# The step pairs of an expert SwiGLU: both row products and the narrow parts moved forward by one weight half

### Which function is being tuned?

```python
def swiglu(h, w_gu, w_down):
    gu = h @ w_gu
    g, u = jnp.split(gu, 2, axis=-1)
    return (jax.nn.silu(g) * u) @ w_down

def moe_swiglu(h, router_w, w_gu, w_down):
    ...
    for e in range(N_EXPERTS):
        out = out + cw[:, e:e + 1] * swiglu(xf, w_gu[e], w_down[e])
    return out.reshape(B, S, D)
```

### What does the change do?

In each step pair VectorE does `summed` ahead of the low part of half n + 10 instead of behind it, `two_lo` ahead of that of n + 14, and `gated` ahead of that of n + 15. ScalarE does `two_hi` ahead of the high part of half n + 14. Nothing is added or left out.

```diff
@@ ScalarE, pair_of_steps
                     silu(s + 1, at + 8)
-                    hi(cyc, n + 13, n + 14)
+                    hi(cyc, n + 13)
                     two_hi(s, 1)
-                    hi(cyc, n + 15)
+                    hi(cyc, n + 14, n + 15)
@@ VectorE, pair_of_steps
+                    summed(s, v)
                     lo(cyc, n + 10)
-                    summed(s, v)
                     lo(cyc, n + 11)
...
                     lo(cyc, n + 13)
                     if i == 1:
                         add_wide(j, 3)
+                    two_lo(s, 1)
                     lo(cyc, n + 14)
-                    two_lo(s, 1)
+                    gated(s + 1, at + 12)
                     lo(cyc, n + 15)
-                    gated(s + 1, at + 12)
                     lo(cyc, n + 16)
```

### What does the profiler show before the change?

One profiled execution on the slowest core, in us unless ns is written; L12 is line 12 of the kernel. 1 busy time (PEld: TensorE's weight loads), 2 busy tenths in 40 slices (PEclk: granted clock), 3 DMA queues, 4 the chain that ended last, 5 costly groups with the idle time before them and its releaser, 6 DMA issues.

```text
span 1627.3 us, 21698 instructions
## 1 busy us (share of the span) xinstructions
PE 1602.9 (99%) x8042; PEld 1341.4 (82%) x8042; DVE 1324.8 (81%) x1151; ACT 1104.6 (68%) x1070; POOL 165.7 (10%) x357
## 2 busy tenths in 40 slices
PE   9999999999999999999999999999999999999996
PEld 7988888888889888888887888888888888888885
DVE  6567756554465677568999999999999999999998
ACT  5355643543444557536688888888978888887885
POOL 0044440000000344403100000000000000000000
PEclk9999999999999999999999999999999999999999
DMA  9744454555545544554899999999999999999994
GB/s 339 280 169 168 169 181 156 216 184 181 195 171 177 182 155 159 192 183 191 324 421 421 421 414 397 421 408 421 409 400 421 403 421 420 402 421 402 422 420 181
DMA packets 71806, 488.90 MB, mean 300 GB/s; under 512 B 8651, under 2 KB 11932, under 8 KB 13212
## 3 DMA queue, kind: packets, MB, share of 16 engines
q1 hardware_dynamic: 68908, 483.37, 75.4%
q10 hardware_dynamic: 2800, 4.23, 0.7%
HBM read 484.94 MB, written 2.62 MB: 300 GB/s over the span
## 4 chain that ended last, share of the span: by engine, by line
PE 67%; DVE 21%; issue 6%; DMA 3%; ACT 2%; DVEq 0%; ACTq 0%; SPq 0%
PE bank L431 15%; PE bank L433 15%; PE bank L432 15%; DVE w_lo L427 8%; PE bank L2030 4%; PE bank L2031 4%; DVE e_bias L427 3%; DMA w_raw<-expert_slabs 3%; PE bank L1808 3%; PE bank L1810 3%; PE bank L1811 3%; DVE e_uy L427 3%; DVE e_v L424 3%; DVE rows L1544 1%; PE bank L2025 1%
## 5 line engine op out<-in xcount | busy, mean ns | idle before, releaser
L427 DVE TENSOR_TENSOR w_lo<-w_raw,w_hi 128x2048 fp32r<-128x2048 f32 x288 | 655.4, 2285 | 200.9 <-ACT w_hi L418 200.2
L418 ACT ACTIVATE w_hi<-w_raw 128x2048 fp32r<-128x2048 f32 x288 | 550.0, 1919 | 360.2 <-PE bank L433 245.7
L431 PE MATMUL bank<-w_hi,hT 128*128 128x512 f32 x784 | 311.9, 398 | 2.1 <-DVE w_lo L1157 1.9
L433 PE MATMUL bank<-w_hi,hT 128*128 128x512 f32 x784 | 306.0, 390 | 0.0
L432 PE MATMUL bank<-w_lo,hT 128*128 128x512 f32 x784 | 305.4, 390 | 0.0
L433 PEld LDWEIGHTS bank<-w_hi,hT 128*128 128x128 f32 x784 | 147.1, 188 | 31.6
L431 PEld LDWEIGHTS bank<-w_hi,hT 128*128 128x128 f32 x784 | 147.4, 188 | 31.2 <-DVE hT L1146 2.7
L432 PEld LDWEIGHTS bank<-w_lo,hT 128*128 128x128 f32 x784 | 147.5, 188 | 28.5
L427 DVE TENSOR_TENSOR e_bias<-w_raw,e_q 128x2048 fp32r<-128x2048 f32 x55 | 125.5, 2283 | 4.3 <-ACT e_q L418 4.3
L427 DVE TENSOR_TENSOR e_uy<-w_raw,e_k 128x2048 fp32r<-128x2048 f32 x56 | 127.9, 2283 | 0.4 <-ACT e_k L418 0.4
L424 DVE TENSOR_TENSOR e_v<-w_raw,hT 128x2048 fp32r<-128x2048 f32 x55 | 125.6, 2283 | 0.8 <-ACT hT L415 0.7
(11 more groups left out here) (361 smaller groups left out, 2865.1 us busy)
## 6 DMA issues: line engine op xcount, KB each, us to landing
w_raw<-expert_slabs SPq DMA_DIRECT2D x334, 1024.0 KB, 8.5
w_raw<-mix_slabs SPq DMA_DIRECT2D x88, 1024.0 KB, 4.8
w_raw<-dense_slabs SPq DMA_DIRECT2D x33, 1024.0 KB, 4.9
bias_lines<-bias ACTq DMA_DIRECT2D x1, 1536.0 KB, 8.3
X<-in_x SPq DMA_DIRECT2D x2, 512.0 KB, 5.9
bias<-bias_lines SPq DMA_DIRECT2D x1, 1024.0 KB, 7.1
yT<-in_ffn_norm_g ACTq DMA_DIRECT2D x2, 512.0 KB, 5.2
v_buf<-expert_slabs SPq DMA_DIRECT2D x1, 1024.0 KB, 4.8
```

Of the source, the lines that this page charges most:

```text
L418: act.activation(hi_slot(n), raw_of(n, early), ACT.Copy).then_inc(hi_ready, 1)
L427: eng.tensor_tensor(lo_slot(n), raw_of(n, early), hi_slot(n), ALU.subtract).then_inc(lo_ready, 1)
L431: pe.matmul(dst, hi, whi, start=first, stop=False, skip_group_check=True)
L433: return pe.matmul(dst, lo, whi, start=False, stop=last, skip_group_check=True)
```

### How long did it take before?

| | before |
|---|---|
| time, median of 3 runs | 1627.81 us (1626.99 to 1627.87) |
| time of the profiled execution, and its span | 1629.09 us, 1627.3 us |
| TensorE matmul, busy | 1602.9 us (99%) |
| VectorE, busy | 1324.8 us (81%) |
| ScalarE, busy | 1104.6 us (68%) |
| expert halves loaded into `w_raw` | 334 of 1 MB, 8.5 us from issue to landing |
| HBM traffic | 484.94 MB read, 300 GB/s over the span |

### What was predicted before the run?

TensorE, VectorE and DMA, all nearly full, were taken to bound the expert blocks, so the reorder only moves idle time. Minus 5 us of waits plus 2 us of new idle made 3 us faster: 1624.8 us, range 1617 to 1632.

### Faster or slower?

The edit hardly moved the run time (+0.39%).

The changed kernel takes 1634.41 us (median of 6 runs, 1633.33 to 1635.94), against 1627.89 us for the kernel before in the same measurement: a ratio of 1.0039, 95% interval 1.0029 to 1.0049. It is slower, by 0.4%.

A forecast was written before the change was run, and what follows sets the result against it.

The forecast's parts named there:

- TensorE, VectorE and DMA are full together: Expert blocks' step pairs, 1150 to 1250 us: TensorE busy 99.7, VectorE 99.3 of 100 us, DMA share 1.00.
- the earlier narrow product frees ScalarE: ScalarE's seven waits at its second silu, 10.9 us, should go; gain 6.1 us at best, about 5 counted.
- VectorE's 4.0 us of waits for a high half: VectorE's waits for high halves behind ScalarE's stops at the silu, 4.0 us, counted as part of the gain.
- TensorE's 2.1 us: TensorE's turns wait 2.1 us for a product; counted as part of the 6.1 us gain at best.
- the earlier wide product costs little: VectorE runs ahead of TensorE by more than the new idle in most pairs; 2 us lasting, narrow high part included.
- the half microsecond: New VectorE idle in one pair: second product at its head at 1104.01 us, TensorE's up half done at 1104.54.
- the narrow high part waits longer for the turn: Narrow high parts, which once waited 0.72 us for TensorE's turn, wait longer one half sooner, a high half behind them.
- The strongest way to the other side: If TensorE sets the pace, 12.5 us lost over 25 pairs against 5 gained: 1635 us; slower overall given 0.25.

### Why was the prediction wrong?

**The main cause.** The wide step's product (gate times up, VectorE) was moved ahead of the low part of one more weight half, 2.2 us sooner in VectorE's list. In two of the seven pairs of each block, the first and the third, TensorE has a gather of the next expert's rows to do ahead of the matmuls that this product needs (1.95 us and 3.68 us in the trace). VectorE then stands in front of the product with its list blocked, 0.84 and 0.98 us in the first block of the changed kernel. Afterwards the same VectorE has row adds that TensorE waits for: in that block TensorE's matmuls lose 0.72 us in the second pair and 0.32 us in the fifth. So the idle time of either engine is handed to the other, and a block takes 215.7 us on average instead of 213.9. Moved alone, this one product took the kernel from 1627.35 to 1635.49 us; moved in those two pairs alone, to 1635.93 us against 1628.34; moved in all other pairs, 1629.30 us, no measurable difference. Put back with the rest of the change kept, it gave 1630.08 us.

**The prediction: 1624.8 us, faster by 3 us. Measured: 1634.4 us, slower by 6.5 us.** Point by point:

- *That TensorE, VectorE and DMA are full together, and the reorder can only move idle time.* Right. The Trainium skill ("Perfetto Trace Analysis", section "Identifying the Most-Contended Engine") says that matmul busy share is no good measure of how close TensorE is to its roofline. The traces here agree: the same matmuls were busy for 1602.9 us before and 1605.8 us after, 99% and 98% of the span, while the kernel lost 6.5 us. What told the loss was the list of waits and the time per block.

- *That the earlier narrow product frees ScalarE, worth about 5 us.* This step failed. ScalarE's wait went, from 10.9 to 1.2 us, but the gain did not come, since the idle time that was counted on did not stand behind it. The prediction took VectorE's 4.0 us of waits for a high half to follow ScalarE's stops. In the kernel before, ScalarE stops for the product in the second and fifth pair of a block (once the sixth), while VectorE's waits for that high half stand in the last and the first pair; the long ones follow a wait of ScalarE for TensorE's gather:

```profile
931.61 0.60 ACT L915 ACTIVATE hT<-bank 128x512 fp32r<-128x512 f32 x1 [2.12 <-PE bank L2025]
...
934.53 2.29 DVE L427 TENSOR_TENSOR e_bias<-w_raw,e_q 128x2048 fp32r<-128x2048 f32 x1 [1.00 <-ACT e_q L418]
...
973.77 0.60 ACT L932 ACTIVATE part<-bank 128x512 f32<-128x512 f32 x1 [1.88 <-DVE rows L1544]
```

While ScalarE stood at the last of these lines, and after it, VectorE worked on without a wait until the third pair. So the long waits stayed, 1.00 us each, new ones of 0.57 to 0.75 us came behind the narrow high part, and the total is 5.1 us. TensorE's 2.1 us were for the wide product, not for the earlier narrow one: they went in the changed kernel and are 4.0 us with the wide product alone put back. In that run ScalarE's silu hardly waited (0.6 us), and the kernel was still 0.13% slower than before, not faster.

- *That the earlier wide product costs little, 2 us with the narrow high part, since VectorE runs ahead of TensorE.* This is the step that decided the outcome, and it failed too: moved alone, the product cost 8.1 us (1627.35 to 1635.49). It was wrong twice. First, its direction: the product waits for TensorE, so a VectorE that is ahead waits the more. Second, its sample: the half microsecond came from a single pair, the sixth of its block. In that pair the changed kernel shows no wait at all; the long ones stand in the first and third pair, where TensorE gathers. In the first block, VectorE waits 0.84 + 0.98 us for TensorE and 0.74 us for a high half behind ScalarE's wait, 2.56 us; a block got 1.8 us longer on average.

- *That the narrow high part waits longer for the turn.* It did, and far more than thought: 37.3 us in 21 waits, against 4.8 in 5. This looks like the largest damage in the profile and is nearly free: with the narrow high and low parts put back and the rest kept, the wait fell to 3.7 us and the time was 1636.17 us. VectorE's 0.74 us for the delayed high half only replaced idle time that it would have spent ahead of the product: with the wide product moved alone, that wait in the third pair was 1.59 us in place of 0.74 + 0.98.

- *The strongest way to the other side, 1635 us, if the half microsecond returns in all 25 pairs.* The time was nearly met, but by luck, since the count is another: not a small wait in every pair, but waits of about 1 us in two pairs of seven, passed on through the row adds.

**What stays open.** The cost is shown for the first and third pair together; that it passes through the row adds, and that the gather is what makes these two pairs differ, is read from the traces and was not tested apart. The matmul waits for row adds, about 1 us per block, are not all of the 1.8 us; where the rest arises was not followed.

The profiled execution of the changed kernel reaches the experts' first product 1.7 us later (769.29 against 767.61 us), and 1.43 us of that are there already at 19 us, at a small VectorE operation of the first layer that both kernels do alike. Just before it TensorE's granted clock was lower for a while, 0.58 of full speed on average from 12 to 14 us, so for part of that time it ran at 1.2 instead of 2.4 GHz. The stretch and the operation, of the kernel before and then of the changed kernel:

```profile
12.00:14.00 2.00, 2.00 (x14) 1.70 (x13) 2.00 (x5) 1.42 (x2) 0.00 (x0) 1.00 1.05 409
18.02 0.17 DVE L1107 TENSOR_SCALAR nwi<-nw 128x2 int32<-128x2 int32 x1
```

```profile
12.00:14.00 2.00, 2.00 (x9) 1.68 (x9) 2.00 (x4) 0.68 (x2) 0.00 (x0) 0.58 1.05 357
19.45 0.17 DVE L1107 TENSOR_SCALAR nwi<-nw 128x2 int32<-128x2 int32 x1
```

In both, TensorE had waited 1.9 us for VectorE ahead of its first weight matmul (at 10.47 and 10.82 us). The clock fell likewise, to 0.50 to 0.52 from 12 to 14 us, in the profiled executions of the three kernels that put one part of the change back, and stayed at 1.00 in those of the three that move the wide product alone. With one profiled execution of each, it is not known whether this belongs to the kernels or to the executions. With the wide product put back the experts' first product stands at 769.23 us: of the 2.5 us between that kernel's span (1629.8) and that of the kernel before (1627.3), 1.6 lie ahead of the experts, and its blocks take 214.1 us against 213.9. So it is not shown that its remaining 0.13% (0.04 to 0.22) comes from the work of the two other parts in the experts' stage. The blocks show the change's own part without this.

### What carries over to other kernels?

Before a dependent instruction is moved forward in an engine's in-order list, compare, in every kind of iteration, when it comes to the head with when its producer is done: a step longer than that slack makes the engine wait (here 2.2 us against 1.24 and 0.03 us), and the iteration looked at was not the one that mattered. Then ask whether the producer soon waits for the same engine in turn: in the fourth pair, too, the slack (1.01 us) was shorter than the step, but with the product moved in all pairs but the first and third no matmul waited for a row add, and the time was kept. Where two full engines have extra work in different iterations, as here, work that sits in front of a wait can be a buffer for the other's extra work. And the size of a wait does not tell its price: 37 us of ScalarE's cost almost nothing, 8 us of VectorE's with 4 us of TensorE's came with nearly the whole loss, which only undoing one part at a time showed.

### What did the runs show that was not expected?

VectorE's idle time can be free or dear in the same kernel. Waits of 0.59 to 0.86 us ahead of the product in the fourth pair of each block, with the product moved in all pairs but the first and third, left the time unchanged (ratio 1.0007, 0.9998 to 1.0016). With the product moved in those two pairs alone, waits of 0.84 and 2.36 us in the first and third pair went with about 2.6 us per block (216.5 against 213.9). The gaps return every block at the same place. The Trainium skill ("Perfetto Trace Analysis", section "Optimization Strategy") says that a gap which repeats can mean too little room in SBUF or PSUM for the next tile; that is not the cause here, since the order of one instruction alone, with the same buffers, makes the gap and removes it.
